# Expert weights of a PEER layer: from eight ScalarE chains a round to VectorE in halves of four

### What is the reference?

```python
eidx = jnp.take_along_axis(cidx, sel, axis=-1)          # 8 x 16 experts of a token
g = jax.nn.softmax(top_s, axis=-1)
u = pu[eidx]
vv = pv[eidx]
a = jax.nn.gelu(jnp.einsum('thkd,td->thk', u, x).astype(f32))
return jnp.einsum('thk,thkd->td', (g * a).astype(vv.dtype), vv).astype(x.dtype)
```

### Which lines change?

ScalarE keeps only the Gelu, now once for four slots (two a round). VectorE does the dot products of a half, waits for that Gelu, multiplies the four results by their gates in one instruction, and makes the four diagonals. The last round of the last tile goes slot by slot (`last_experts`). TensorE and GpSimd keep their code and what they wait for.

```diff
-            def weights_of(n, t, i):
-                for s in range(SLOTS):
-                    count = (n * ROUNDS + i) * SLOTS + s + 1
-                    act.wait_ge(a_ok, count)
-                    act.activation(gslot[:, s:s + 1], aslot[:, s:s + 1], ACT.Gelu_apprx_tanh).then_inc(ge_ok, 1)
-                    act.wait_ge(ge_ok, count)
-                    act.activation(wslot_e[:, s:s + 1], gflat[:, t, bass.ds(i * SLOTS + s, 1)], ACT.Copy,
-                                   scale=gslot[:, s:s + 1]).then_inc(w_ok, 1)
-                    act.wait_ge(w_ok, count)
-                    act.activation(diag[:, s, :], ident, ACT.Copy, scale=wslot_e[:, s:s + 1]).then_inc(diag_ok, 1)
+            def gelus(n, i):
+                for g in range(2):
+                    act.wait_ge(a_ok, (n * ROUNDS + i) * 2 + g + 1)
+                    c = slice(HALF * g, HALF * g + HALF)
+                    act.activation(gslot[:, c], aslot[:, c], ACT.Gelu_apprx_tanh).then_inc(ge_ok, 1)
...
             def experts(n, t, i):
+                for g in range(2):
+                    s0 = HALF * g
+                    c = slice(s0, s0 + HALF)
+                    for s in range(s0, s0 + HALF):
+                        dve.wait_ge(landed[s], (n * ROUNDS + i) * 16 + 16)
+                        last = v.tensor_tensor_reduce(slots[s][:, 0:DM], slots[s][:, 0:DM], hn[:, t, :], 1.0, 0.0,
+                                                      ALU.mult, ALU.add, aslot[:, s:s + 1])
+                    last.then_inc(a_ok, 1)
+                    dve.wait_ge(ge_ok, (n * ROUNDS + i) * 2 + g + 1)
+                    v.tensor_tensor(wslot_e[:, c], gslot[:, c], gflat[:, t, bass.ds(i * SLOTS + s0, HALF)],
+                                    ALU.mult).then_inc(w_ok, 1)
+                    dve.wait_ge(w_ok, (n * ROUNDS + i) * 2 + g + 1)
+                    for s in range(s0, s0 + HALF):
+                        v.tensor_scalar(diag[:, s, :], ident, wslot_e[:, s:s + 1], None, ALU.mult).then_inc(diag_ok, 1)
+
+            def last_experts(n, t, i):
                 for s in range(SLOTS):
+                    count = (n * ROUNDS + i) * 2 + s + 1
                     dve.wait_ge(landed[s], (n * ROUNDS + i) * 16 + 16)
                     v.tensor_tensor_reduce(slots[s][:, 0:DM], slots[s][:, 0:DM], hn[:, t, :], 1.0, 0.0,
                                            ALU.mult, ALU.add, aslot[:, s:s + 1]).then_inc(a_ok, 1)
+                    dve.wait_ge(ge_ok, count)
+                    e = i * SLOTS + s
+                    v.tensor_tensor(wslot_e[:, s:s + 1], gslot[:, s:s + 1], gflat[:, t, e:e + 1], ALU.mult).then_inc(w_ok, 1)
+                    dve.wait_ge(w_ok, count)
+                    v.tensor_scalar(diag[:, s, :], ident, wslot_e[:, s:s + 1], None, ALU.mult).then_inc(diag_ok, 1)
```

More of the change, by code:

```diff
@@ L721, in _ @@
             gate_exp(0)
-            gflat = gates.rearrange("p t h k -> p t (h k)")
-            def weights_of(n, t, i):
-                for s in range(SLOTS):
-                    count = (n * ROUNDS + i) * SLOTS + s + 1
-                    act.wait_ge(a_ok, count)
-                    act.activation(gslot[:, s:s + 1], aslot[:, s:s + 1], ACT.Gelu_apprx_tanh).then_inc(ge_ok, 1)
-                    act.wait_ge(ge_ok, count)
-                    act.activation(wslot_e[:, s:s + 1], gflat[:, t, bass.ds(i * SLOTS + s, 1)], ACT.Copy,
-                                   scale=gslot[:, s:s + 1]).then_inc(w_ok, 1)
-                    act.wait_ge(w_ok, count)
-                    act.activation(diag[:, s, :], ident, ACT.Copy, scale=wslot_e[:, s:s + 1]).then_inc(diag_ok, 1)
+            def gelus(n, i):
[3 more added lines that the diff above has]
+                    act.activation(gslot[:, c], aslot[:, c], ACT.Gelu_apprx_tanh).then_inc(ge_ok, 1)
             steps = routing_steps()
@@ L746, in _ @@
                                 read(f"qq{k[0]}", qqT[:, qq_block[k[0]], :], ACT.Copy, bank(f"qq{k[0]}")[:, 0:PROMPT])
-                        weights_of(n, t, i)
+                        gelus(n, i)
                         if steps[i] and steps[i][0] == "experts":
@@ L752, in _ @@
                     for i in range(late):
-                        weights_of(n, t, i)
+                        gelus(n, i)
                         if steps[ROUNDS + i][0] == "experts":
                             gate_exp(steps[ROUNDS + i][1])
-                    with act.Fori(late, ROUNDS) as i:
-                        weights_of(n, t, i)
+                    final = n == NT - 1
+                    with act.Fori(late, ROUNDS - final) as i:
+                        gelus(n, i)
+                    for s in range(SLOTS if final else 0):
+                        act.wait_ge(a_ok, (NT * ROUNDS - 1) * 2 + s + 1)
+                        act.activation(gslot[:, s:s + 1], aslot[:, s:s + 1], ACT.Gelu_apprx_tanh).then_inc(ge_ok, 1)
                 act.wait_ge(ss1, 4 + HM + n)
@@ L1492, in route_experts @@
                 link(v.tensor_tensor(g, g, over(st[:, 28:28 + n], 2, PK), ALU.mult))
+            gflat = gates.rearrange("p t h k -> p t (h k)")
             def experts(n, t, i):
+                for g in range(2):
[13 more added lines that the diff above has]
+            def last_experts(n, t, i):
                 for s in range(SLOTS):
+                    count = (n * ROUNDS + i) * 2 + s + 1
                     dve.wait_ge(landed[s], (n * ROUNDS + i) * 16 + 16)
@@ L1543, in _ @@
                     take_step(*steps[ROUNDS + i])
-                with dve.Fori(late, ROUNDS) as i:
+                final = n == NT - 1
+                with dve.Fori(late, ROUNDS - final) as i:
                     experts(n, ORDER[n], i)
+                if final:
+                    last_experts(n, ORDER[n], ROUNDS - 1)
                 finish(n, ORDER[n])
```

### What does the profiler show before the change?

How to read it: one execution, slowest core, us unless ns; L and a number is a source line. 1 busy time by engine, 2 the same in 40 slices (tenths; PEclk the granted TensorE clock), 3 DMA queues, 4 the chain that set the end, 5 groups by cost and what they waited for, 6 DMA issues and landing times.

```text
span 1374.6 us, 12457 instructions
## 1 busy us (share of the span) xinstructions
PE 1155.5 (84%) x3320; PEld 557.0 (41%) x3320; DVE 799.4 (58%) x1837; ACT 463.8 (34%) x1355; POOL 678.0 (49%) x898
## 2 busy tenths in 40 slices
PE   6999899999999997778767778788777877777776
PEld 4546555577855553333323333222222322222222
DVE  4005534866656777878778786455555544455444
ACT  2101200320242433433324343443444444444443
POOL 0002112000255556566655666767776777767772
PEclk9999999989999999798997889999998999999999
DMA  8321528432489999999998999999999999999996
GB/s 316 120 80 62 105 52 295 190 130 116 172 341 384 373 378 422 374 421 386 403 421 338 421 374 407 417 417 422 422 422 422 423 422 422 422 413 422 422 421 268
DMA packets 68825, 454.86 MB, mean 331 GB/s; under 512 B 7241, under 2 KB 14765, under 8 KB 17329
## 3 DMA queue, kind: packets, MB, share of 16 engines
q0 software_dynamic: 55296, 402.68, 71.2%
q1 hardware_dynamic: 12656, 48.60, 10.3%
q10 hardware_dynamic: 832, 3.08, 0.7%
HBM read 446.62 MB, written 7.71 MB: 331 GB/s over the span
## 4 chain that ended last, share of the span: by engine, by line
PE 36%; DMA 30%; POOL 12%; issue 9%; DVE 8%; ACT 4%; POOLq 1%; DVEq 0%; ACTq 0%; SPq 0%
DMA arena<-in_peer_uv,arena 29%; PE ps L1068 10%; PE ps L802 7%; POOL arena L575 7%; PE ps L808 4%; PE ps L1060 4%; POOL arena L574 3%; PE ps L922 3%; POOL arena L563 2%; PE ps L1042 2%; DVE arena L1499 2%; ACT arena L736 1%; ACT arena L733 1%; PE ps L1015 1%; DVE arena L1261 1%
## 5 line engine op out<-in xcount | busy, mean ns | idle before, releaser
L1068 PE MATMUL ps<-arena 128*128 128x512 f32 x1536 | 755.9, 633 | 190.6 <-ACT arena L736 190.4
L1499 DVE CUSTOM_DVE_ANT_0 arena<-arena 128x1024 f32<-128x1024 f32 x384 | 468.1, 1231 | 374.3 <-DMA arena<-in_peer_uv,arena 373.4
L1068 PEld LDWEIGHTS ps<-arena 128*128 128x128 f32 x1536 | 285.7, 198 | 655.6 <-ACT arena L736 369.0
L575 POOL DMA_INDIRECT arena<-in_peer_uv,arena x384 | 445.5, 1160 | 85.9 <-issue 76.9
L731 ACT ACTIVATE arena<-arena 128x1 f32<-128x1 f32 x384 | 77.3, 201 | 469.4 <-DVE arena L1499 466.1
L563 POOL COPY arena<-arena 128x4 uint32 (+1 forms) x96 | 71.9, 749 | 223.6 <-ACT arena L736 223.2
L736 ACT ACTIVATE arena<-arena 128x128 f32<-128x128 f32 x384 | 154.2, 402 | 12.5
L574 POOL TENSOR_TENSOR arena<-arena 128x1 f32<-128x1 f32 x384 | 132.3, 344 | 34.2 <-POOL arena L563 14.5
L733 ACT ACTIVATE arena<-arena 128x1 f32 (+1 forms) x384 | 113.0, 294 | 32.5
L802 PE MATMUL ps<-arena 128*128 128x384 f32 (+1 forms) x336 | 112.2, 492 | 0.0
L616 ACT ACTIVATE arena<-ps 128x512 f32<-128x512 f32 (+2 forms) x63 | 30.6, 511 | 239.5 <-PE ps L1060 70.7
(11 more groups left out here) (230 smaller groups left out, 710.1 us busy)
## 6 DMA issues: line engine op xcount, KB each, us to landing
arena<-in_w_in SPq DMA_DIRECT2D x8, 2048.0 KB, 7.6
arena<-in_w_pq SPq DMA_DIRECT2D x4, 2048.0 KB, 9.9
arena<-in_peer_uv,arena POOLq DMA_INDIRECT x384, 9.6
arena<-in_w_out SPq DMA_DIRECT2D x3, 1024.0 KB, 7.0
arena<-in_state_C ACTq DMA_DIRECT2D x1, 2064.0 KB, 10.3
out_new_C_s<-arena SPq DMA_DIRECT2D x1, 2064.0 KB, 6.6
arena<-in_cache_k SPq DMA_DIRECT2D x4, 512.0 KB, 7.0
arena<-in_cache_v SPq DMA_DIRECT2D x1, 2048.0 KB, 16.5
```

Source lines behind the costliest of these rows:

```text
L575: nc.gpsimd.indirect_dma_start(slots[HALF * g + s], None, d["peer_uv"], bass.IndirectOffsetOnAxis(ap=isl[g][:, s:s + 1], axis=0)).then_inc ...
L1068: last = mm(ps[:, BANKS + half, :], diag[:, s, :], slots[s][:, DM + 512 * half:DM + 512 * half + 512], start=first and s == 0, stop=final ...
L1499: v.tensor_tensor_reduce(slots[s][:, 0:DM], slots[s][:, 0:DM], hn[:, t, :], 1.0, 0.0, ALU.mult, ALU.add, aslot[:, s:s + 1]).then_inc(a_ok, 1)
```

### How fast was the old version?

| what | value |
|---|---|
| time, median of 3 runs | 1376.4 us (1368.02 to 1377.19) |
| the profiled execution | 1376.4 us |
| its span | 1374.6 us |
| PE / DVE / ACT / POOL busy | 84% / 58% / 34% / 49% |
| dot products on VectorE (L1499) | 384, mean 1231 ns |
| Gelu, gate, diagonal on ScalarE (L731, L733, L736) | 384 each, mean 201, 294 and 402 ns |
| products on TensorE (L1068) | 1536 recorded, mean 633 ns, four of them a slot |
| gathers (L575) | 384, 402.68 MB in all |
| the chain that ended last | PE 36%, DMA 30%, POOL 12%, DVE 8%, ACT 4% |

### Did it help?

Run time went up by 5.4%.

The changed kernel took 1446.72 us (median of 4 runs, 1444.89 to 1459.73) against 1375.04 us for the kernel before (median of 4 runs, the three of the table above and one more): a ratio of 1.054 with a 95% interval of 1.048 to 1.060. It is 72 us slower.

What follows compares the result with a forecast made beforehand. Gathers of expert rows were taken to set the pace. Routing steps at 10 to 20 us plus 3 to 4 us at each of two boundaries made 16 to 28 us lost, less some overlap: 1394 us, range 1373 to 1414 us.

Steps and rivals of the forecast that it cites:

- In plain rounds a slot comes every 2.49 us whatever the engines do: Plain rounds: expert-row gathers set a fixed pace, so only the time in which the DMA queue runs dry can change.
- 1.98 us a slot: Tile boundary: the last tile's sum waits for four products of 1.98 us behind one batch, some 5.6 us later.
- Ten routing steps: Five pairs of steps: gathers restart about 2 us later, the queue already dry; 2 to 4 us a pair, 10 to 20 us.
- two boundaries: Tile boundaries: the last tile's sum comes some 5.6 us later, partly absorbed; 3 to 4 us lost at each.
- The sum: Routing steps and tile boundaries together: 16 to 28 us lost, less a little overlap at the first boundary.
- The routing term: Behind ten routing steps in five pairs, later gather restarts cost 2 to 4 us a pair, 10 to 20 us.
- took 2 us off for the full queue: Tile boundary: the queue was full there, so 2 us of the some 5.6 us delay were taken as absorbed.
- VectorE's added work: On VectorE, Gelu wait, short multiply and four diagonals: about 1.5 us per half, 3 us per round, delaying gathers after routing.
- The forecast's other side: Everywhere, eight slots of queue hide the later release and freed ScalarE answers sooner: about 1372 us; within 1% had chance 0.36.

### Why was the prediction wrong?

The main cause of the 72 us is the batch: the four slots of a half now reach TensorE together, behind the half's fourth dot product. With this batch put into ScalarE's old chain, and VectorE's work as before, the kernel took 1449.2 us, as slow as the changed one (1446.7). Two parts of the loss are told apart by run. About 35 us are TensorE's halved clock at the start of the bursts (a half's products in a row): with two more products behind each half in the second and third tile, which nothing reads, the changed kernel took 1411.8 us. The other 35 us lie mostly in the rounds that also route and at the second tile boundary. About half of them are in the first tile, where nothing was added in that run, so whether the clock has a part there stays open; its mean from 400 to 860 us was 0.90 before and 0.89 after.

- **"In plain rounds a slot comes every 2.49 us whatever the engines do."** This step failed. It took the full DMA queue of the kernel before as a property of those rounds, but the queue is full only while the slots come back in time. In the changed kernel plain rounds moved 388 GB/s (1200 to 1300 us) in place of 419, and the third tile, which does not route, took 24.5 us more. The loop of a half's fourth slot was never added up: in one round its dot product started at 906.2, its refill at 918.7, the next dot product at 927.8 us, which is 21.6 us against 19.9 for eight gathers.
- **The burst was sized at 1.98 us a slot.** Four slots took 7.13 us at the full clock, but 8.5 to 9.7 us in the rounds read behind a gap of 3.7 to 5.5 us; in one such burst the clock was granted at 0.50 (1.2 GHz) for its first 4 us. The prediction had no term for it. In the kernel before, the gap between products was 0.5 us and the clock stayed at 1.00 in these rounds. The Trainium skill, "TensorE: Matmul & The Clock Gate", section "HAM oscillation — how this bites in real kernels", describes such a pattern: waits between bursts, and each burst starts cold. This case's trace agrees in part: a burst behind a gap of 5.52 us had 0.50 in its first 4 us and 1.00 after them, but the next, behind 0.61 us, took the 7.13 us of the full clock.
- **Ten routing steps were put at 10 to 20 us, two boundaries at 3 to 4 us each.** The later release is there: behind one routing step the first gather started 6.2 us after the start of the fourth dot product, where it had started 3.4 us after it. The sum was too small: with the clock kept up in the plain rounds, 35 us remained (1411.8 against 1376.6 us), where the sum had 16 to 28. The routing term is the one that was too small: the first tile alone lost 18 us in that run's profile (738.6 against 720.3 us), and the second tile's five routing rounds are not in that. At the second boundary VectorE's wait for the tile's sum went from 3.16 to 9.19 us, 6.0 us more where 5.6 were reckoned, but that agreement is luck: the last burst took 9.69 us, and with the clock kept up the wait was 6.64 us. TensorE's gap behind it grew too, from 6.92 to 10.14 us, because four dot products had to come before the next product; the prediction had no term for that, and took 2 us off for the full queue. At the first boundary TensorE's gap was no longer than before (12.52 against 12.99 us).
- **VectorE's added work** was used as a term of the routing loss. It is the smaller part: the kernel before with that work added, and nothing else, took 1386.8 us, 14 us more. Runs do not show how much of the routing rounds' loss the work and the batch share; in single profiles the batch alone, on ScalarE, already lost 19 us in the first tile, against 21 in the changed kernel.
- **The forecast's other side** (1372 us, eight slots of queue hide the later release everywhere) has the same flaw: at the full clock the queue does hide it in plain rounds, at 421 GB/s with the added products, and the clock is what the batch takes away.

The direction was right, and not by luck alone, as 35 us stayed lost with the clock kept up in the plain rounds; the range (1373 to 1414 us) missed by 33 us, about what the halved clock cost.

### What carries over to other kernels?

When a change hands work over in larger groups, add up the loop of the last buffer of a group (the last input, the group's processing, the whole burst of the consumer, the refill) and set it against the time in which the ring of buffers turns once; a full queue in the old trace says nothing of that loop. A consumer that was steady with short gaps becomes one with bursts and long gaps; here TensorE's gaps went from 0.5 us to as much as 5.5 us, and the burst behind that one ran its first 4 us at a granted clock of 0.50. Halving the group was enough for the plain rounds: with groups of two slots they moved 422 GB/s and the kernel took 1397.2 us, though still 25 us more than the kernel before.

### What did the runs show of the hardware?

Work added to TensorE made the kernel faster: two products that nothing reads, behind each half of the second and third tile, brought 1446.7 us down to 1411.8, with a granted clock of 1.00 in place of 0.88 in the plain rounds. The clock fell without a late slot, too. In the changed kernel two halves in a row, behind gaps of 2.52 and 2.76 us, ran at 1.00 in 7.13 us each and at full rate; the next came on time behind a gap of 2.81 us, and the clock was 0.50 (1.2 GHz) in its first 4.8 us. It and the half behind it took 17.06 us in place of twice 7.13; the gap behind them was 4.34 us, and the next burst took 9.69. So the loss keeps itself up: the slow burst makes late slots, the late slots a longer gap, and the next burst is slow again.
